# Last attention's first stage: order of the projection pairs, gate pairs behind instead of among the others

**Profiler page.** The page is one execution under the profiler, slowest core; times in us unless marked ns, Lnnn a source line. Parts: engine busy times, 40 slices in busy tenths (PEclk is TensorE's granted clock), DMA queues, the critical chain, the costliest instruction groups (busy, mean ns, idle before and its releaser), DMA issues. The chain is left out here.

```text
span 4040.3 us, 77269 instructions
## 1 busy us (share of the span) xinstructions
PE 3813.5 (94%) x33864; PEld 2815.1 (70%) x33864; DVE 2297.2 (57%) x3568; ACT 884.3 (22%) x1689; POOL 1155.9 (29%) x860
## 2 busy tenths in 40 slices
PE   7999999999999999999998888888899999999998
PEld 3488887758888855555555677777757888558445
DVE  2577814658565149925443355555426877663695
ACT  1411100110120020021012544444212222541102
POOL 0144544204454420001331422233013554103202
PEclk9999999999999999999999999999999999999999
DMA  2233323433442212101323311111202333111221
GB/s 73 59 115 126 114 94 126 160 132 125 145 148 84 73 52 62 43 21 63 128 95 129 135 43 43 40 35 35 81 15 71 107 104 110 66 42 55 73 63 52
DMA packets 196057, 336.95 MB, mean 83 GB/s; under 512 B 17040, under 2 KB 149136, under 8 KB 187280
## 3 DMA queue, kind: packets, MB, share of 16 engines
q1 hardware_dynamic: 192000, 321.59, 23.9%
q0 software_dynamic: 3728, 10.49, 1.0%
HBM read 285.91 MB, written 38.80 MB: 80 GB/s over the span
## 5 line engine op out<-in xcount | busy, mean ns | idle before, releaser
L1016 PE MATMUL lin_ps<-hn,ring 128*128 128x256 f32 (+1 forms) x3520 | 1001.0, 441 | 8.1 <-DVE hn L2548 3.8
L1016 PEld LDWEIGHTS lin_ps<-hn,ring 128*128 128x128 f32 x3520 | 666.8, 190 | 317.0 <-issue 250.0
L1016 PE MATMUL lin_ps<-arena 64*64 64x64 f32 (+5 forms) x10040 | 762.2, 260 | 88.2 <-issue 31.9
L1016 PE MATMUL lin_ps<-arena,ring 128*128 128x256 f32 (+1 forms) x3200 | 769.6, 395 | 13.0 <-DVE arena L3009 9.4
L1016 PEld LDWEIGHTS lin_ps<-arena 64*64 64x64 f32 (+2 forms) x10040 | 578.7, 144 | 202.9 <-issue 115.6
L1016 PEld LDWEIGHTS lin_ps<-arena,ring 128*128 128x128 f32 x3200 | 609.0, 191 | 138.1 <-issue 54.2
L2548 DVE SCALAR_TENSOR_TENSOR arena<-arena,vec 128x512 f32<-128x512 f32 (+2 forms) x491 | 384.5, 860 | 1.0
L1953 ACT ACTIVATE arena<-lin_ps 128x512 f32<-128x512 f32 (+3 forms) x379 | 193.6, 526 | 781.8 <-PE lin_ps L1016 750.6
L3490 POOL TENSOR_TENSOR arena<-ring 128x512 f32<-128x512 f32 x67 | 89.2, 1332 | 904.6 <-PE lin_ps L1016 541.6
L1016 PE MATMUL sum_ps<-arena 64*64 64x64 f32 (+1 forms) x7176 | 312.8, 223 | 32.0 <-issue 23.6
L3490 POOL TENSOR_TENSOR ring<-ring 128x512 f32<-128x512 f32 x67 | 102.4, 1528 | 734.9 <-PE lin_ps L1016 429.6
(11 more groups left out here) (272 smaller groups left out, 4979.9 us busy)
## 6 DMA issues: line engine op xcount, KB each, us to landing
ring<-w_up SPq DMA_DIRECT2D x32, 1024.0 KB, 5.9
ring<-w_down SPq DMA_DIRECT2D x32, 1024.0 KB, 5.2
arena<-w_mod SPq DMA_DIRECT2D x24, 1024.0 KB, 7.8
arena<-w_mod SPq DMA_DIRECT2D x12, 2048.0 KB, 7.6
features<-arena SPq DMA_DIRECT2D x64, 384.0 KB, 6.1
ring<-w_conv_in SPq DMA_DIRECT2D x16, 1024.0 KB, 5.7
ring<-w_attn SPq DMA_DIRECT2D x16, 1024.0 KB, 5.8
ring<-features SPq DMA_DIRECT2D x40, 384.0 KB, 3.5
```

The source lines that it names most:

```text
L1016: return pe.matmul(out, lhsT, rhs, start=start, stop=stop)
```

**Timings so far.**

| what | value |
|---|---|
| median of 3 runs | 4041.78 us (4034.43 to 4050.17) |
| profiled execution | 4042.22 us, its span 4040.3 us |
| TensorE busy over the span | 3813.5 us (94%) |
| VectorE busy | 2297.2 us (57%) |
| ScalarE, GpSimd busy | 884.3 us, 1155.9 us |
| mean granted TensorE clock | 0.989 of full speed |
| loads `ring<-w_attn`, 1024 KB each | 5.8 us to landing (median) |
| first to last take of the 24 pairs on VectorE (L2735) | 3066.4 to 3426.5 us |
| places (from 0) of the g pairs before | 6, 9, 12, 15, 18, 21, 22, 23 |
| places of the g pairs after | 16 to 23 |

**Task.**

```python
q, k, v, g = jnp.split(h @ w_in, cuts, axis=-1)
q = rope2d(rmsnorm(split_heads(q, ATTN_Q_HEADS), q_g), cos, sin)
k = rope2d(rmsnorm(split_heads(k, ATTN_KV_HEADS), k_g), cos, sin)
v = split_heads(v, ATTN_KV_HEADS)
kc, vc = jnp.split(hc @ w_in[:, ATTN_QW:ATTN_QW + 2 * ATTN_KVW], 2, axis=-1)
...
o = blocked_attention(q, k_all, v_all)
y = (o * jax.nn.silu(g)) @ w_out
```

**Change tried.** The order of the 24 pairs. The numbers of the tasks beside the pairs (context, sums of squares, turning of the values) follow from the list, and so do the weights that each step loads and the steps at which stores are issued. Nothing else differs; the work is the same.

```diff
-ATTN_ORDER = ["kv0", "q0", "kv1", "q1"]
-for _r in range(2, 8):
-    ATTN_ORDER += [f"kv{_r}", f"q{_r}", f"g{_r - 2}"]
-ATTN_ORDER += ["g6", "g7"]
+ATTN_ORDER = [f"{_x}{_r}" for _r in range(8) for _x in ("kv", "q")] + [f"g{_r}" for _r in range(8)]
```

**Outcome.** Run time went up by 1.1%.

The kernel with the new order took 4088.05 us (median of 4 runs, 4084.9 to 4091.11), the kernel before 4039.65 us (median of 4 runs beside them, 4034.43 to 4050.17). The ratio is 1.011, 95% interval 1.0095 to 1.0125: 38 to 51 us slower.

What follows compares the result with a forecast made beforehand. TensorE was taken to bound the stage, busy 40.00 of 40 us, so the new order could only add waits. Four gate stalls of 8.5 us, 34 us, on the kernel before gave 4075 us, range 4060 to 4088 us.

Steps and rivals of the forecast that it cites:

- the forecast stops: Ahead of g1 to g4's takes TensorE, needing the first bank, stands still four times: 8.5 us each, 34 us.
- The main cause: One made_g buffer: g1 to g4's takes wait for the previous gate pair's store, issued behind a load; 34 us.
- One stop's size: At a gate take: load's issue about 0.7 us, store's issue 0.37, landing about 7, first take 0.5; 8.5 us.
- its strongest counter: At gate stores: no queueing behind the load, landing in 2.8 us; four 4.4 us stalls, 4059 us; within 0.5%: chance 0.14.
- That from g4's store on nothing changes: Late gate pairs: no such wait stands in front of the store, and g5 to g7 run as before; no cost.
- g7's take in the kernel before began 4.9 us after g6's Silu: Stage end, old order: g7's take waited 4.17 us while TensorE was still at g7's products, so it cost nothing.
- the sum: Over the stage: four gate stalls of 8.5 us, 34 us; nothing for VectorE's load, stage end unchanged.
- that sixteen kv and q pairs in a row cost nothing: Kv and q row: VectorE, busy 37.67 of 40 us, still waited 1.66 us for TensorE's products; counted as nothing.

**Why the prediction was right, and where it was short.**

The prediction said slower, 4075 us with a range of 4060 to 4088 us. Measured were 4088.05 us, at the very edge of the range: the way and the mechanism were right, the size was too small. The forecast added 34 us to the kernel before; the medians differ by 48.4 us, and the profiled stage, from kv0's first product to g7's Silu, is 44.8 us longer (413.3 against 368.6 us). In the trace these 44.8 us are 32.9 us of the forecast stops, 10.5 us of slow products behind stops and 1.2 us of another stop; the last 3.6 us up to the medians lie in the scatter of the rest of the kernel.

**The main cause, as forecast.** In the new order the gate pairs follow each other, there is one buffer for a made gate pair, and the store of one is issued only when the next has been multiplied, behind a 1 MB load. VectorE takes the next gate pair out of the banks only when that store has landed, and TensorE waits for this take. The trace has four such stops, 9.0, 7.9, 8.0 and 8.0 us, 32.9 us; the forecast was four of 8.5, 34 us. Two runs show the cause from two sides: with the store alone issued as soon as its Silu is done, the stage's excess fell from 44.8 to 9.8 us (ratio 1.0024, 1.0013 to 1.0035), and with the stores as late as ever but a second buffer to 8.8 us (ratio 1.0019, 1.0008 to 1.0029). So 35 to 36 us of the 44.8 are this wait and the slow products that hang on it. The early store in the old order changed nothing (ratio 0.9998).

**One stop's size.** The forecast took 7 us for a landing behind the load, and named as its strongest counter that the store would land in 2.8 us regardless. With the store put ahead of the load, still late, three stops fell from 7.9 to 3.7 us, and the stage by 18.7 us: the load in front was real. By the Trainium skill, "DMA: Bandwidth & Descriptors", section "Queues, rings and completion order", each transfer engine consumes the descriptors of a ring in order; the trace agrees, with 6.70 us from issue to take behind the load and 3.15 us ahead of it.

**That from g4's store on nothing changes: held.** The takes of g5, g6 and g7 stopped TensorE no more; the last three pairs ran without a stop. The one figure read slightly wrong, that g7's take in the kernel before began 4.9 us after g6's Silu (it was 5.0 us), is not in the sum.

**Missed: the clock behind a stop.** The sum had only the stops. Behind each, TensorE ran slower: in the 6 to 7 us after them the granted clock was 0.64, 0.57, 0.76 and 0.62 of full speed, between its two levels, 1.2 and 2.4 GHz (0.5 and 1.0), and after three of the four stops nearer the lower one. The pairs behind the stops took 13.9 to 15.3 us instead of 12.1, 10.5 us in all. The trace before already showed a clock of 0.96 in the stretch from 3400 to 3440 us, where the stage ends, and this was not used. When TensorE was kept busy with idle products in the stops, the clock stayed at 1.00, the pairs took 12.3 us and the stage was 8.9 us shorter, with the stops as long as they were. This is the step that failed in the sum: a stop was priced at its length, 8.5 us, where one of 8 us costs some 10.5. The Trainium skill, "TensorE: Matmul & The Clock Gate", Part 1, says that "the default state is throttled, and activity releases the throttle"; this trace agrees, with 0.57 behind the stop ahead of g3 and 1.00 in the rest of that pair.

**Wrong: that sixteen kv and q pairs in a row cost nothing.** The prediction saw VectorE 94% busy among such pairs and counted zero, since it still waited 1.66 us for TensorE. Within the row this held: TensorE was busy 40 of 40 us, and the wait was still 1.73 us near its end. The step that failed is that the row was looked at, and not what follows it. VectorE's work for a kv or q pair comes two pairs later, so that for kv7 and q7 falls into 12.1 us gate pairs. Ahead of kv7's normalization stood q6's rotation too, which the old order had finished earlier: between q7's take and g0's VectorE had 14.5 us of work, and g0's take came 2.4 us after g0's last product. It shows as 1.2 us ahead of g1; another 4.8 us lie hidden under the 9.0 us stop ahead of g2, and come out once the store is early or the buffer doubled, with 2.3 to 2.5 us of slow products behind. This is nearly all of the 8.8 to 9.8 us that both remedies left; the last 1.2 us with the early store stand ahead of and in g3, where that store queues behind q7's. With 6.7 us of VectorE's work for q7 left out on top of the early store the 4.8 us stop vanished, but only 3.3 us came back, since the stop ahead of g3 grew from 0.9 to 3.0 us. That q6's rotation makes the difference to the old order is read from the traces, and no run tried it.

The parts overlap, so they are not to be added: in the new order the backlog adds 1.2 us and the 0.2 us behind it, and alone it would cost about 9.

**What to carry to other kernels.**

When an order is changed so that pieces of one kind follow each other, count for each buffer of that kind how far its reuse lies from its release, and look at what the release waits for in the program of the engine that issues it: here a store that stood behind a wait for the next piece made a single buffer a stop of 8 us per piece. Look also at the first pieces behind a heavy row, since deferred work of a busy engine lands there. And price a stop of TensorE with the slow products behind it.

**What the runs showed of the hardware that had not been expected.**

Shorter stops were followed by slow products too. With the store put ahead of the load the stops were 4.8, 3.7, 3.7 and 3.7 us, and the products behind them took 8.6 us more than undisturbed ones, against 10.3 us behind the stops of 9.0 and 7.9 to 8.0 us. So halving a stop left most of this part of its cost. Behind the stops of 0.9 to 1.2 us it was 0.2 us.

The first multiplication of VectorE's rotation, `128x512` float32 from two tiles on the chip, had very different durations. In the new order it took 4.3 us in all seven q pairs up to q6, and each time GpSimd's first addition of weight blocks (1.3 us each, four in a row) began 0.05 us after it. At seven other places, with GpSimd adding already when it began, it took 1.5 us, and with GpSimd idle 0.7 us. In the kernel before it took 4.3 us in the first three q pairs only. The last of the seven lies between q7's take and g0's, where the kernel before had 1.5 us, so it is part of the backlog. What stretches it was not tried.
